# Attention steps begun among the pool projections, and two heads' key rests moved to GpSimd

**Trace summary.** The page is one execution under the profiler, slowest core; times in us unless marked ns, Lnnn a source line. Parts: engine busy times, 40 slices in busy tenths (PEclk is TensorE's granted clock), DMA queues, the critical chain, the costliest instruction groups (busy, mean ns, idle before and its releaser), DMA issues.

```text
span 723.3 us, 14171 instructions; the slowest of 8 cores (718.3 to 723.3 us)
## 1 busy us (share of the span) xinstructions
PE 670.4 (93%) x4622; PEld 633.2 (88%) x4622; DVE 457.8 (63%) x925; ACT 342.4 (47%) x714; POOL 125.1 (17%) x164
## 2 busy tenths in 40 slices
PE   7999999857879999999999999999996899999996
PEld 7888879746668899999999999999895799999996
DVE  3982214777765658977788788788767325444444
ACT  4955126646755646444444544435736443222222
POOL 2268204758310001010000000000025200000000
PEclk9999999988999999999999999999998999999999
DMA  8952213321130345344344444444893098989801
GB/s 241 253 158 86 81 38 130 96 82 30 31 131 29 94 170 155 118 146 145 116 146 147 175 146 139 125 146 147 248 316 94 6 275 277 277 278 282 273 28 38
DMA packets 29032, 106.57 MB, mean 147 GB/s; under 512 B 3712, under 2 KB 3904, under 8 KB 28448
## 3 DMA queue, kind: packets, MB, share of 16 engines
q1 hardware_dynamic: 27120, 98.83, 43.8%
q0 software_dynamic: 1840, 6.83, 3.2%
HBM read 101.65 MB, written 2.49 MB: 144 GB/s over the span
## 4 chain that ended last, share of the span: by engine, by line
PE 62%; DVE 16%; issue 8%; POOL 6%; ACT 5%; DMA 2%; DVEq 0%; SPq 0%; ACTq 0%; POOLq 0%
PE PS L1427 25%; PE PS L1448 14%; PE PS L1517 6%; DVE wlo L969 6%; PE PS L1743 6%; DVE conv L972 4%; PE PS L1633 2%; DMA xraw<-xt 2%; POOL wsum L425 2%; ACT whi L621 1%; POOL pooled L425 1%; PE PS L1685 1%; DVE v1T L969 1%; PE PS L1457 1%; PE PS L1558 1%
## 5 line engine op out<-in xcount | busy, mean ns | idle before, releaser
L969 DVE TENSOR_TENSOR wlo<-wraw,whi 128x1024 fp32r<-128x1024 f32 x90 | 110.9, 1243 | 48.7 <-ACT whi L621 48.7
L1427 PE MATMUL PS<-xhi,whi 128*128 128x322 f32 x368 | 116.4, 316 | 0.0
L1427 PE MATMUL PS<-xhi,wlo 128*128 128x322 f32 x368 | 114.5, 311 | 0.0
L1427 PE MATMUL PS<-xlo,whi 128*128 128x322 f32 x368 | 114.3, 311 | 0.0
L621 ACT CAST whi<-wraw 128x1024 fp32r<-128x1024 f32 x92 | 94.1, 1044 | 29.0 <-PEq L1522 10.7
L1448 PE MATMUL PS<-x,wbig 128*128 128x140 f32 x704 | 87.5, 283 | 0.0
L1448 PEld LDWEIGHTS PS<-x,wbig 128*128 128x128 f32 x704 | 85.4, 190 | 0.0
L1427 PEld LDWEIGHTS PS<-xlo,whi 128*128 128x128 f32 x368 | 69.8, 190 | 0.4
L1427 PEld LDWEIGHTS PS<-xhi,whi 128*128 128x128 f32 x368 | 69.3, 188 | 0.4
L1427 PEld LDWEIGHTS PS<-xhi,wlo 128*128 128x128 f32 x368 | 69.7, 189 | 0.0
L969 DVE TENSOR_TENSOR resid<-PS,resid 128x320 f32<-128x320 f32 (+3 forms) x112 | 48.2, 457 | 28.3 <-PE PS L1427 10.5
(11 more groups left out here) (244 smaller groups left out, 1431.0 us busy)
## 6 DMA issues: line engine op xcount, KB each, us to landing
wraw<-w SPq DMA_DIRECT2D x92, 512.0 KB, 3.5
wbig<-w SPq DMA_DIRECT2D x82, 512.0 KB, 5.4
xraw<-xt SPq DMA_DIRECT2D x3, 1024.0 KB, 14.9
whi<-whi SPq DMA_DIRECT2D x6, 256.0 KB, 3.6
resid<-xf POOLq DMA_DIRECT2D x1, 1288.0 KB, 8.1
xraw<-xt SPq DMA_DIRECT2D x2, 512.0 KB, 7.2
out_v<-values POOLq DMA_DIRECT2D x1, 768.0 KB, 6.9
invc<-invc POOLq DMA_DIRECT2D x1, 644.0 KB, 5.4
```

What stands on the lines that cost most here:

```text
L969: return nc.vector.tensor_tensor(dst, a, b, op)
L1427: last = nc.tensor.matmul(dst, w, x, start=start and i == 0, stop=stop and i == 2, skip_group_check=check)
```

**Timings so far.**

| | us |
|---|---|
| median of 3 runs | 726.25 (726.17 to 726.62) |
| the profiled execution | 724.94 |
| its span on the slowest core (others 718.3 to 723.2) | 723.3 |
| TensorE busy in the span | 670.4 |
| VectorE busy | 457.8 |
| ScalarE busy | 342.4 |
| GpSimd busy | 125.1 |

**Task.**

```python
z = h @ w_in
q, k, v, u = jnp.split(z, [A_WIDTH, 2 * A_WIDTH, 3 * A_WIDTH], axis=-1)
q, k = rope(q, pos), rope(k, pos)                  # 4 heads, 2 maps (m) of 64 channels each
s = jnp.einsum('bqhmd,bkhmd->bhmqk', q, k) * (A_DH ** -0.5)
p = jax.nn.softmax(jnp.where(mask, s, -jnp.inf), axis=-1)
a = p[:, :, 0] - lam * p[:, :, 1]
a = rmsnorm(jnp.einsum('bhqk,bkhe->bqhe', a, v), subln) * (1.0 - lam_init)
...
# pooling: sliding means of widths 2, 4, 8, 16, one per channel group, minus u, times pool_w
out = jnp.concatenate([a, p_pool], axis=-1) @ w_out
```

**Change tried.**

- The pool projections take scores in: unit `UU+1` those of step 0, map 0, after half of its eight matmul groups; `UU+2` step 0, map 1, and step 1, map 0; `UU+3` step 1, map 1, and step 2, map 0. Step 2, map 1, opens the loop. The query projections write to PSUM banks 4 to 7 in place of 0 to 3, since the scores use 0 to 3.
- The key slots of heads 0 to 3 are 4, 0, 2, 0 in place of 4, 2, 0, 2. Head 1 waits for units up to 13 to be done, in place of 15. Output weights 2 and 3 now wait for the scores of step 11, and 4 and 5 for those of step 8.
- The doubled half of head 0's keys for map 0 comes by a DMA in place of ScalarE copies. The copies by DMA of the other heads, and the loads of the first output weights, are placed anew in SyncE's order.
- `key_rests` computes the rests of the keys of heads 2 and 3 on GpSimd, behind the first and third sliding means. VectorE keeps heads 0 and 1.
- VectorE takes pool rows 2 and 3 out of PSUM in steps 1 and 2. The exponentials of steps 0 and 1 go to two buffers of their own (`exps`), which lie on the rotary tables and on raw weight slots.
- ScalarE copies the transposed tile of step j-2 between the two exponentials of step j.

The core of the diff:

```diff
-AT_SLOT = [4, 2, 0, 2]
-
-AT_FREE = {UO0: 3, UO0 + 1: 3, UO0 + 2: 9, UO0 + 3: 9, UO0 + 4: 12, UO0 + 5: 12}
+AT_SLOT = [4, 0, 2, 0]
+
+AT_FREE = {UO0: 3, UO0 + 1: 3, UO0 + 2: 12, UO0 + 3: 12, UO0 + 4: 9, UO0 + 5: 9}
...
                 for m in range(2):
-                    sp.dma_start(whi[HALVES[1 - m], AT_SLOT[h] + m].bitcast(F32), whi[HALVES[m], AT_SLOT[h] + m].bitcast(F32)).then_inc(S("k_twice"), 16)
+                    sp.dma_start(whi[HALVES[1 - m], AT_SLOT[h] + m].bitcast(F32), whi[HALVES[m], AT_SLOT[h] + m].bitcast(F32)).then_inc(S(f"k_twice{2 - h % 2}"), 16)
             for n in range(5, SPLIT):
+                if n == UO0:
+                    sp.wait_ge(S("k_hi"), 1)
+                    sp.dma_start(whi[HALVES[1], AT_SLOT[0]].bitcast(F32), whi[HALVES[0], AT_SLOT[0]].bitcast(F32)).then_inc(S("k_twice0"), 16)
+                    keys_twice(1)
+                    sp.wait_ge(S("at_tr"), 2)
+                if n == UO0 + 2:
+                    keys_twice(2)
                 if n == UO0 + NR:
-                    for h in range(1, A_H):
-                        keys_twice(h)
+                    keys_twice(3)
...
             pool.dma_start(out["v"], V[:, 5:8, :]).then_inc(S("st"), 16)
-            for i in range(RQ - 2, RQ):
-                rope(i)
-            pool.wait_ge(S("r_add"), RQ)
-            cached_keys(slice(3, 4))
-            pool.wait_ge(S("k_all"), 2)
-            pool.dma_start(out["k"][:, 3:4], K[:, 3:4, F0:KV]).then_inc(S("st"), 16)
-            for i in range(RQ, RK1):
-                rope(i)
...
             pool.wait_ge(S("mask"), 1)
+            for i in range(RQ - 2, RQ + 1):
+                rope(i)
+            pool.wait_ge(S("r_add"), RQ + 1)
+            mask_beside(qs[:, 0, 2], qs[:, 0, 3], slice(M_B, M_A1))
+            for i in range(RQ + 1, RK1):
+                rope(i)
+            cached_keys(slice(3, 4))
+            pool.wait_ge(S("k_all"), 2)
+            pool.dma_start(out["k"][:, 3:4], K[:, 3:4, F0:KV]).then_inc(S("st"), 16)
             pool.wait_ge(S("r_add"), RK1)
-            for b in range(2):
-                mask_beside(qs[:, b, 2], qs[:, b, 3], slice(M_B, M_A1))
+            mask_beside(qs[:, 1, 2], qs[:, 1, 3], slice(M_B, M_A1))
...
+            pool.wait_ge(S("w_used"), UU + 2)
+            mask_beside(wlo[:, AT_SLOT[1]], wlo[:, AT_SLOT[1] + 1], slice(M_A, M_B))
+            def key_rests(h):
+
+                for m in range(2):
+                    pool.wait_ge(S("k_hi"), 2 * h + m + 1)
+                    pool.wait_ge(S("k_lo"), 2 * h + m)
+                    rows = HALVES[m]
+                    tt(wlo[rows, AT_SLOT[h] + m], K[rows, h, :], whi[rows, AT_SLOT[h] + m].bitcast(F32), ALU.subtract).then_inc(S("k_lo"), 1)
+                pool.wait_ge(S("k_lo"), 2 * h + 2)
...
             pool.wait_ge(S("w_used"), UO0)
+            mask_beside(wlo[:, AT_SLOT[2]], wlo[:, AT_SLOT[2] + 1], slice(M_A, M_B))
...
             pool.dma_start(poolw[:, :, :], io["pool_w"]).then_inc(S("pool_in"), 16)
-            for g in range(2):
-                first = AT_SLOT[g + 1]
-                mask_beside(wlo[:, first], wlo[:, first + 1], slice(M_A, M_B))
+            pool.wait_ge(S("pool_in"), 32)
...
                 window_mean(g)
-                if g == 1:
-                    beside(2)
-            beside(3)
+                if g in (0, 2):
+                    beside(2 + g // 2)
+                    key_rests(2 + g // 2)
...
             weight_lo(UO0 + 1)
-            pool.wait_ge(S("r_cos"), RQ)
+            pool.wait_ge(S("at_tr"), 1)
...
             rope(7)
-            for h in range(A_H):
-                weights_to(UQ + h + LOOK)
-                rope(RQ + h)
...
                 act.wait_ge(S("k_all"), 1 if h < 3 else 2)
-                act.wait_ge(S("w_used"), UO0 if h else UQ + A_H)
+                act.wait_ge(S("w_used"), UU + 2 if h == 1 else UO0)
...
                     nc.scalar.copy(whi[HALVES[m], AT_SLOT[h] + m], K[HALVES[m], h, :]).then_inc(S("k_hi"), 1)
-                if h == 0:
-                    for m in range(2):
-                        last = nc.scalar.copy(whi[HALVES[1 - m], AT_SLOT[h] + m], K[HALVES[m], h, :])
-                    last.then_inc(S("k_twice0"), 1)
+
+            def split_first(m):
+
+                act.wait_ge(S("k_all"), 1)
+                act.wait_ge(S("w_used"), UQ + 3 + m)
+                if m:
+                    nc.scalar.copy(whi[HALVES[0], AT_SLOT[0] + 1], K[HALVES[1], 0, :])
+                nc.scalar.copy(whi[HALVES[m], AT_SLOT[0] + m], K[HALVES[m], 0, :]).then_inc(S("k_hi"), 1)
...
-                act.wait_ge(S("r_add"), RK1)
+                act.wait_ge(S("r_add"), RK1 if h else RQ + 1)
...
-            split_hi(0)
+            weights_to(UQ + 3)
+            rope(RQ)
+            weights_to(UU)
+            rope(RQ + 1)
+            weights_to(UU + 1)
+            split_first(0)
+            rope(RQ + 2)
             query_parts(0)
-            query_parts(1)
+            weights_to(UU + 2)
+            rope(RQ + 3)
+            split_first(1)
...
                         act.wait_ge(S("at_tr"), j - 1)
-                    if j == 0:
-                        act.wait_ge(S("w_used"), UO0)
+                    if j == 1:
+                        lo_done(act, UU + 1)
                     for m in range(2):
+                        if m:
+                            transposed(j - 2)
                         act.wait_ge(S("at_m"), 2 * j + m + 1)
-                        nc.scalar.activation(E[0:nq, j % 2, m, 0:L],
+                        nc.scalar.activation(exps(j)[0:nq, m, 0:L],
...
                                              accum_out=(es0[0:nq, j:j + 1], esum[0:nq, j % 2, 1:2])[m]).then_inc(S(f"at_e{m}"), 1)
-                if j >= 2 and j - 2 < NA:
-                    i = j - 2
-                    nq, nb = AT_TILES[i % 3][1], (AT_KEYS[i % 3] + P - 1) // P
-                    act.wait_ge(S("at_tr"), i + 1)
-                    if i >= 2:
-                        act.wait_ge(S("at_pv"), i - 1)
-                    for half in range(2):
-                        n = min(4, nb - 4 * half)
-                        nc.scalar.copy(AT[:, i % 2, 4 * half:4 * half + n, 0:nq],
-                                       PS[:, 4 + half, 0:4 * AT_W].rearrange("p (b q) -> p b q", q=AT_W)[:, 0:n, 0:nq]).then_inc(S("at_tev"), 1)
+                        if j == 0 and m == 0:
+                            weights_to(UU + 3)
+                else:
+                    transposed(j - 2)
+                if j == 0:
+                    query_parts(1)
+                    split_hi(1)
...
                     nc.scalar.copy(oT[:, h, a:a + nq], PS[:, 6, 0:nq]).then_inc(S("at_o"), 1)
-                if j % 3 == 0 and j // 3 + 1 < A_H:
-                    split_hi(j // 3 + 1)
+                if j in (1, 5):
+                    split_hi((j + 3) // 4 + 1)
...
             rope(7)
-            for h in range(A_H):
-                weights_to(UQ + h + LOOK)
-                rope(RQ + h)
...
                 if h:
-                    dve.wait_ge(S("w_used"), UO0)
-                if h == 3:
-                    dve.wait_ge(S("at_s1"), 6)
+                    dve.wait_ge(S("w_used"), UU + 2)
...
+            def maximum(j, m):
+
+                nq, L = AT_TILES[j % 3][1], AT_KEYS[j % 3]
+                dve.wait_ge(S(f"at_s{m}"), j + 1)
+                nc.vector.tensor_reduce(nm[0:nq, j % 2, m:m + 1],
+                                        PS[0:nq, 2 * m:2 * m + 2, :].rearrange("p b n -> p (b n)")[:, 0:L],
+                                        AX_X, ALU.max, negate=True).then_inc(S("at_m"), 1)
...
-                nq, L = AT_TILES[j % 3][1], AT_KEYS[j % 3]
                 for m in range(2):
-                    dve.wait_ge(S(f"at_s{m}"), j + 1)
-                    nc.vector.tensor_reduce(nm[0:nq, j % 2, m:m + 1],
-                                            PS[0:nq, 2 * m:2 * m + 2, :].rearrange("p b n -> p (b n)")[:, 0:L],
-                                            AX_X, ALU.max, negate=True).then_inc(S("at_m"), 1)
-
-            dve.wait_ge(S("w_used"), UQ + A_H)
-            for m in range(2):
+                    maximum(j, m)
+
+            def key_masks(m):
...
                 rows = slice(64 * (1 - m), 64 * (1 - m) + 64)
+                dve.wait_ge(S("w_used"), UQ + 3 + m)
                 nc.vector.tensor_copy(wlo[rows, AT_SLOT[0] + m], masks[rows, M_A:M_B]).then_inc(S("k_mask0"), 1)
-            for g in range(4):
-                if g == 1:
-                    key_lo(0, 0)
-                    key_lo(0, 1)
-                    query_lo(0)
-                if g == 3:
-                    maxima(0)
-                    query_lo(1)
+
+            def pool_rows(g):
...
                     dve.wait_ge(S("rb"), 1)
+                    dve.wait_ge(S("k_all"), 2)
...
+
+            weights_to(UQ + 3)
+            rope(RQ)
+            weights_to(UU)
+            rope(RQ + 1)
+            weights_to(UU + 1)
```

(129 more changed lines are left out.)

**Outcome.** New time over old: 0.9874, so faster.

The changed kernel takes 716.23 us (median, 715.64 to 717.47) against 725.59 for the kernel before in the same comparison: a ratio of 0.9874, 95% interval 0.986 to 0.9889, or 9.4 us less. The prediction was 709.

What follows compares the result with a forecast made beforehand. TensorE's waiting in the even mixer's attention was taken as the loss: five slices at a 0.90 share gain 14.1 us, a full clock up to 7 more; 17 of these 21 counted, giving 709 us, range 701 to 720.

Steps and rivals of the forecast that it cites:

- the early start of attention: Even mixer's attention: scores of steps 0 to 2 go between the pool projections; no size of its own given.
- the later stages merely shift: Stages behind the even mixer's attention: they shift unchanged, with no gain or loss of their own.
- the sum: Even mixer's attention, TensorE: gain of 14.1 us from idle time plus up to 7 from the clock, 17 of 21 counted.
- five stretches: Slices in 140:170, 180:190 and 200:210 of the even mixer's attention, where TensorE is idle 17.6 of 50 us.
- a good one (0.90): Stretch 210:220, attention steps following each other: TensorE busy 9.03 of 10 us, the share taken for the five slices.
- The clock term: TensorE in the five slices: a clock that stays full gives up to 7 us more, estimated from granted shares.
- the key rests of two heads come off VectorE's path: Attention: four 64-partition subtractions leave VectorE for GpSimd, 9.4 us there; VectorE stays nearly full.
- a row of 2.36: Profile row for GpSimd: the same operation on as many elements a partition takes 2.36 us.
- GpSimd's query copy at 184.05 us: Attention head 2: said to start only after this copy, which stands behind three of the four sliding means.
- GpSimd's means from near 153: GpSimd in attention: by an estimate its sliding means start near 153 us; the fourth ends in time for step 12.
- heads 2 and 3 free near 163 and 180: Attention: by an estimate GpSimd frees head 2 near 163 us and head 3 near 180, earlier than before the change.
- The way to a slower kernel: Head 0's keys or queries stop TensorE in pool projections; slowed GpSimd holds heads 2, 3 and output weights: about 730 us; slower 0.07.

**Why the prediction had the direction and not the size.**

The main cause of the 9.4 us (725.59 to 716.23), as the only part shown to win most of them by itself, is a detail of the diff that neither the list of the change nor the prediction names: for heads 1 to 3 the scores of map 0 wait for the rests of map 0 alone, where before they waited for those of both maps. Put alone into the kernel before, this took it from 725.18 to 718.54 us (ratio 0.9902, 0.9881 to 0.9923); taken out of the changed kernel, it raised 716.23 to 719.79 (717.38 to 723.06).

It is not the whole, and the parts overlap. Without the split wait the rest of the change still won 5.4 us (725.18 to 719.79), and 6.6 and 5.4 are more than 9.4. The other part that counts is the early start of attention, which the prediction did name: with the scores of steps 1 and 2 behind the pool projections again the changed kernel took 718.52 (714.07 to 718.94), and with the first exponential waiting for the last projection as well 722.53, though the wait was split there. By the medians over the cores, head 1 began 8.8 us earlier with the whole change, 5.9 with all but the split wait, and 1.2 with the split wait alone, which gained 4.5 and 6.2 at heads 2 and 3.

- **Right: faster, and inside the range of 701 to 720.** The output projection began 11.0 us earlier on the profiled cores (227.2 to 216.2 us). The prediction had the later stages merely shift; from there to the end of the span it was 496.1 us before and 498.2 after.

- **Mis-sized: the sum.** It counted TensorE's idle time in five stretches, supposed that they would reach the share of a good one (0.90), which gives 14.1 us, added up to 7 for a full clock, and kept 17 of these 21. From 140 to 220 us TensorE was busy 58.0 of 80 us before and 67.1 after (profiled executions), so 9.1 us were filled. The clock term hardly came: the granted clock was 0.66, 0.66, 0.83 and 0.83 in four stretches before and 0.86, 0.68 and 0.70 in three after, the last two where heads 2 and 3 began behind waits of 4.42 and 2.69 us. Busy time times the missing share of the clock is 6.9 us before and 6.0 after (an estimate from these rows), so some 0.9 of the 7. TensorE alone does not bound these steps: VectorE was busy 9.54 of 10 us from 150 to 160 and 9.02 from 180 to 190, and with the key rests of heads 2 and 3 computed by neither engine the kernel took 711.89, 4.3 us less.

- **Wrong: that the key rests of two heads come off VectorE's path when GpSimd computes them.** With the rests back on VectorE the kernel took 716.05, the same within the spread as with them on GpSimd (716.23); without them, 711.89. Their length on GpSimd was foreseen (2.35 and 2.34 us in head 2 on the slowest core, by a row of 2.36). Not foreseen was what they do to VectorE: an operation on 108x1, 0.22 us without them, took 2.38 and ended with GpSimd's subtraction, and a combination took 1.99 where 1.20 is usual. In head 2 this is 2.2 + 0.8 = 3.0 us, against the 2 x 1.23 = 2.5 us of the two operations that VectorE was spared (its busy time over the span went from 457.8 to 459.3 us).

- **Wrong: that head 2 began late because of GpSimd's query copy at 184.05 us.** That copy, which stands behind all four sliding means and not three, is head 3's, which was wanted only at 205.8. Head 2's was made at 168.25, behind the second mean. What released head 2 was VectorE's rest of map 1 (183.71 to 184.94; scores from 185.62), which the list of waits hides: it puts the wait down to GpSimd's copy for the next head, which fell just before the scores. Moving the copy up could therefore bring nothing by itself.

- **Wrong in time: GpSimd's means from near 153, heads 2 and 3 free near 163 and 180.** The first mean began at 162.26 us on the slowest core, later than before (159.19): GpSimd issued the load of the pool weights at 154.96, behind mask copies that had stood after that load in the kernel before, and idled 6.08 us until it landed. The heads began at 174.8 and 193.8 (medians). GpSimd's key rests ended at 172.8 and 190.5 on the slowest core, and VectorE's query rests, held up with the operations ahead of them, came last (from 173.8 and 193.6). With these two steps earlier the time was 714.83, 1.4 less: they had not been the only thing that was late. What the late mean cost was not isolated.

- **The way to a slower kernel came true in small.** The prediction saw it in TensorE stopped inside the pool projections, and in GpSimd's subtractions slowed to twice their time. TensorE was stopped there once, for 2.77 us at 135.2 to 138.0, by VectorE's key rest of head 0, map 1. GpSimd's first subtraction of head 2 took at most 3.28 us, on two of the eight cores, in place of 2.35, so not twice its time; on all eight cores VectorE's small operation at that place was held up, to between 1.70 and 2.39 us. The loss was inside the gain.

The early start of the softmax has no price of its own. Own buffers for the first exponentials gave the kernel before 0.8 us (0.9987, 0.9974 to 1.0001) though they began 3.7 us earlier, and 0.5 on top of the split wait; in the changed order with step 0 alone early, making that exponential wait again cost 4.0 us (718.52 to 722.53). In the old order VectorE's work right behind it lay beside GpSimd's mask copies (one key rest took 2.05 us in place of 1.22); whether that is why was not isolated. The kernel of 722.53 has the split wait, the new key slots and the new orders, and yet took 4.0 us more than the kernel before with the split wait alone (718.54). That suggests that some of the other parts cost time by themselves; which was not shown. Nor was the last 2.3 us between the split wait alone (718.54) and the whole change (716.23) taken apart by more than the run with step 0 alone early.

The Trainium skill says of VectorE and GpSimd, in "SBUF — State Buffer", section "SBUF: two separate sides", that they share a port pair which is "an exclusive lock, not a bandwidth split": a VectorE operation with two SBUF inputs and a GpSimd operation that reads SBUF shut each other out for a whole instruction, and whichever starts first has the pair. By that rule a VectorE operation of one column that comes behind GpSimd's would last until GpSimd's ends; the trace agrees in the ends, at 170.00 and 169.98 us, while the recorded starts, 167.62 and 167.63, lie too close to tell which came first. In "Perfetto Trace Analysis", section "Optimizing Scalar/DVE Operations", the Trainium skill concludes that offloading between these two "might not help"; here the kernel took 716.05 us with the work on VectorE and 716.23 with it on GpSimd, the same within the noise.

**What to carry to other kernels.**

Where one engine waits for two halves of a preparation before it starts on the first, try splitting the wait ahead of any move of work: here a few changed counts won 6.6 us by themselves, and all the rest of the change, with new slots, a new order and a second engine, 5.4 without them. The idle time of the engine that waits was a poor measure of the gain (17 us counted, 9.4 won); look at the engine that it waits for, and at whether that one has a gap in the same stretch. Moving four subtractions from VectorE to GpSimd took nothing off this kernel's time, since VectorE's operations beside them took longer; test such a move by leaving the work out and by putting it back. And check in the program, by the counts, which operation a wait was for: the one that ended last before it need not be the one.

**What the runs showed of the hardware.**

Beside GpSimd's subtraction of 64x1024 a VectorE operation of 0.22 us lasted 2.38, and both ended together, within 0.03 us; cores 0, 3 and 7 show the same pair, with 2.32 to 2.39 us. The maxima, which read PSUM, kept their 1.0 us each in the same stretch (two in 1.94 us at 169.92). After waits of 4.42 and 2.69 us TensorE began heads 2 and 3 at its lower level: the score matmuls of 512 columns followed each other every 0.43 us in place of 0.23, and the granted clock of those stretches was 0.68 and 0.70. The length of a wait did not settle that alone: after one of 2.77 us at 154.81 the score matmuls of head 1 followed each other every 0.23 us.
